# Moving weight sums, modulation products and weight splits in a two-layer transformer kernel

**Trace summary.** One profiled execution on the slowest core, in us unless ns is written; L12 is line 12 of the kernel. 1 busy time (PEld: TensorE's weight loads), 2 busy tenths in 40 slices (PEclk: granted clock), 3 DMA queues, 4 the chain that ended last, 5 costly groups with the idle time before them and its releaser, 6 DMA issues.

```text
span 2911.9 us, 36847 instructions
## 1 busy us (share of the span) xinstructions
PE 2754.0 (95%) x14456; PEld 2299.8 (79%) x14456; DVE 1728.8 (59%) x2539; ACT 1421.1 (49%) x2335; POOL 212.7 (7%) x259
## 2 busy tenths in 40 slices
PE   6999999989989999899899999999999999999998
PEld 4888886778877778788899878777667776788887
DVE  4478843436645546887989552784547644654434
ACT  4644434435635545767676444444546635433222
POOL 0023311011001000000000000321000000000000
PEclk9999999999999999999999999999999999999999
DMA  6322167098269134345566232224021220423232
GB/s 243 116 66 71 64 208 179 15 273 213 77 193 263 41 131 152 125 152 162 185 204 210 82 107 68 88 95 146 11 92 62 88 66 20 165 82 100 94 98 90
DMA packets 100022, 356.46 MB, mean 122 GB/s; under 512 B 11216, under 2 KB 11472, under 8 KB 98640
## 3 DMA queue, kind: packets, MB, share of 16 engines
q1 hardware_dynamic: 79936, 248.19, 25.5%
q0 software_dynamic: 19920, 105.99, 13.2%
HBM read 327.91 MB, written 84.94 MB: 142 GB/s over the span
## 4 chain that ended last, share of the span: by engine, by line
PE 41%; DVE 6%; ACT 3%; issue 2%; DMA 1%; SPq 0%; DVEq 0%; ACTq 0%
PE slot L860 35%; PE slot L1394 4%; DVE wl L2185 1%; PE slot L1361 1%; DVE ada_prod L2844 1%; DMA raw<-w_merge_dram 1%; ACT b_high L2024 1%; ACT ada_prod L1965 1%; DMA raw<-w_dram 0%; ACT wh L1511 0%; DVE b_low L2774 0%; DVE X L2794 0%; ACT UR L2046 0%; DMA SS<-g_kept 0%; PE slot L1071 0%
## 5 line engine op out<-in xcount | busy, mean ns | idle before, releaser
L860 PE MATMUL slot<-Hh,wh 128*128 128x512 f32 (+1 forms) x1872 | 701.3, 376 | 29.5 <-issue 11.8
L860 PE MATMUL slot<-Hh,wl 128*128 128x512 f32 (+1 forms) x1872 | 665.7, 357 | 0.0
L860 PE MATMUL slot<-Hl,wh 128*128 128x512 f32 (+1 forms) x1872 | 664.8, 356 | 0.0
L2185 DVE TENSOR_TENSOR wl<-raw,wh 128x1024 fp32r<-128x1024 f32 (+1 forms) x374 | 430.4, 1151 | 278.8 <-ACT wh L1511 276.2
L1511 ACT ACTIVATE wh<-raw 128x1024 fp32r<-128x1024 f32 (+1 forms) x374 | 366.5, 981 | 390.7 <-PE slot L860 237.8
L860 PEld LDWEIGHTS slot<-Hh,wh 128*128 128x128 f32 x1872 | 357.4, 191 | 85.2 <-issue 25.3
L860 PEld LDWEIGHTS slot<-Hh,wl 128*128 128x128 f32 x1872 | 356.2, 191 | 51.4
L860 PEld LDWEIGHTS slot<-Hl,wh 128*128 128x128 f32 x1872 | 357.9, 192 | 48.0 <-issue 6.0
L1394 PE MATMUL slot<-b_high,wh 128*128 128x384 f32 x784 | 270.3, 345 | 33.1 <-DVE wl L2185 19.6
L1394 PE MATMUL slot<-b_low,wh 128*128 128x384 f32 x784 | 267.1, 341 | 0.0
L1394 PE MATMUL slot<-b_high,wl 128*128 128x384 f32 x784 | 266.8, 340 | 0.0
(11 more groups left out here) (314 smaller groups left out, 4843.5 us busy)
## 6 DMA issues: line engine op xcount, KB each, us to landing
raw<-w_dram SPq DMA_DIRECT2D x190, 512.0 KB, 3.6
raw<-w_gate_dram SPq DMA_DIRECT2D x64, 512.0 KB, 3.5
raw<-w_sums SPq DMA_DIRECT2D x56, 512.0 KB, 3.6
ada_g_raw<-ada_dram POOLq DMA_DIRECT2D x55, 512.0 KB, 4.3
raw<-w_merge_dram SPq DMA_DIRECT2D x64, 256.0 KB, 3.7
w_sums<-w_dram POOLq DMA_DIRECT2D x14, 1024.0 KB, 11.3
w_sums<-w_sums POOLq DMA_DIRECT2D x14, 1024.0 KB, 8.4
ada_g_raw<-ada_dram SPq DMA_DIRECT2D x25, 512.0 KB, 4.5
```

The lines of the kernel that those rows point to most:

```text
L860: return pe.matmul(dst, lhsT, rhs, start=start, stop=stop)
L2185: dve.tensor_tensor(wl[to][:, 0:size, :], raw[p][:, 0:size, :], wh[to][:, 0:size, :].bitcast(f32), ALU.subtract).then_inc(low_done.sem, 1)
```

**Timings so far.**

| what | value |
|---|---|
| median time | 2919.35 us |
| the profiled execution's own time, its span | 2913.71 us, 2911.9 us |
| PE (TensorE) busy | 2754.0 us (95%) |
| DVE (VectorE) busy | 1728.8 us (59%) |
| ACT (ScalarE) busy | 1421.1 us (49%) |
| DMA moved | 356.46 MB, mean 122 GB/s |
| granted TensorE clock, mean | 0.983 of full |

**Task.**

```python
for l in range(DEPTH):                      # 2 layers, 512 latent + 256 context tokens, D_MODEL 1024
    mod   = split(silu(c)     @ ada_w[l] + ada_b[l], 6)     # modulation vectors, latent side
    mod_c = split(silu(c_ctx) @ ada_w[l] + ada_b[l], 6)     # context side
    h, hc = modulate(rmsnorm(x), mod[0], mod[1]), modulate(rmsnorm(xc), mod_c[0], mod_c[1])
    p, pc = h @ w_in[l], hc @ w_in[l]
    ya, yb, yg, yd = four token mixers (A, B: window + sink, C: gated linear, D)
    x = x + mod[2] * gated_merge([ya, yb, yg, yd], gates, w_branch[l], w_o[l])
    x = x + mod[5] * (relu(modulate(rmsnorm(x), mod[3], mod[4]) @ w1)**2 @ w2)
    # context side the same in the first layer; the second layer needs it only as keys and values
```

**Change tried.** It does four things. The weight sums' pieces are issued one per turn, a turn being one or three score tiles of branch A, B or D, two phases in each branch, the last phase in the block stage between modulation tiles. The 32 single-sided modulation products of the second layer leave the block stage for second-layer jobs; four more of the first layer's are done beside its output projection (two in a job there). In the block stage 3 + 16 products remain, in phases 0, 2, 4 and 6. And from job 3 of the block stage on, the weights of job i + 2 are split (ScalarE's `high`, VectorE's `low`) before, not after, the next operand (`step_high`, `step_low`).

```diff
             return (0, job) if job < N_FIRST else (1, job - N_FIRST)
 
         FIRST_BLOCK_TILE = sum(N_PROJ.values()) + KT
-        WEIGHT_SUMS = {"C": (), "A": (0, 1), "B": (2, 3, 4), "D": (5, 6)}
+        WEIGHT_SUMS = {"A": (0, 1), "B": (2, 3), "D": (4, 5)}
 
         def proj_slot_at(branch, n, p):
...
                 if jobs >= 2:
                     sp.wait_ge(low_done.sem, jobs - 1)
                 tile(src, raw, raw_full, jobs % 2, size)
-                if jobs - 1 in ADA_JOBS:
-                    ada_tile(ADA_JOBS.index(jobs - 1))
+                for t in ADA_OF.get(jobs - 1, ()):
+                    ada_tile(t)
                 jobs += 1
 
             def ada_tile(t):
 
-                if t == 0:
-                    sp.wait_ge(job_done.sem, 2)
+                if t in (0, ADA_SECOND):
+                    sp.wait_ge(job_done.sem, 2 if t == 0 else N_FIRST + 2)
                 sp.wait_ge(ada_read.sem, ADA_FIRST + max(t - 1, 0))
                 sp.dma_start(ada_g_raw[t % 2][:, :, :], w_ada[ADA_FIRST + t]).then_inc(ada_g_full[t % 2].sem, 16)
...
         @block_.gpsimd
         def _(pool):
             w = Counts(pool)
-            def modulation_tiles():
-
-                for t in range(ADA_EARLY, ADA_ALL):
-                    pool.wait_ge(ada_read.sem, ADA_FIRST + t - 1)
-                    pool.dma_start(ada_raw[t % 2][:, :, :], w_ada[ADA_FIRST + t]).then_inc(ada_full[t % 2].sem, 16)
-
-            def weight_sums(phase):
+            def modulation_tile(t):
+
+                pool.wait_ge(ada_read.sem, ADA_FIRST + t - 1)
+                pool.dma_start(ada_raw[t % 2][:, :, :], w_ada[ADA_FIRST + t]).then_inc(ada_full[t % 2].sem, 16)
+
+            def weight_sums(phase, turn):
 
                 def piece(ap):
                     return ap.rearrange("b p k n -> (b p) (k n)")
...
                         pool.wait_ge(lvl_done.sem, w.next(lvl_done, 2))
 
 
-                    if layer == 0:
-                        for phase in WEIGHT_SUMS[b]:
-                            weight_sums(phase)
+                    if layer == 0 and b != "C":
+                        paced_sums(b)
                     pool.wait_ge(y_low.sem, w.next(y_low, outputs(b, layer)))
                     if after != "M":
                         pool.wait_ge(gate_ready.sem, w.next(gate_ready, {"C": 2, "A": KT - 2 - SMALL_PIECES + GATES_FIRST}.get(b, KT)))
                         tables(after, layer)
-                        if layer == 0 and after == BRANCHES[-1]:
+                        if after == BRANCHES[-1]:
                             condition_rows()
                     else:
-                        if layer == 0:
-                            condition_rows()
+                        condition_rows()
                         per = KT // X_PIECES
                         for c in range(X_PIECES):
                             pool.wait_ge(gate_ready.sem, w.next(gate_ready, KT - GATES_FIRST + per if c == 0 else per))
...
                             src = xT if layer == 0 else x_kept
                             pool.dma_start(X[:, piece, 0:nq], src[:, piece, 0:nq]).then_inc(x_in[c].sem, 16)
                 if layer == 0:
-                    modulation_tiles()
+                    tiles = iter(range(ADA_EARLY, ADA_SECOND))
+                    for _ in range(N_GATE - ADA_EARLY + 2):
+                        modulation_tile(next(tiles))
+                    weight_sums(BLOCK_PHASES - 1, lambda: modulation_tile(next(tiles)))
+                    for t in tiles:
+                        modulation_tile(t)
 
 
         @block_.tensor
...
                         context_parts(0)
                     if i == 14:
                         squared_hidden(i - 1)
+                    if i > 2:
+                        high(n_job + i + 2)
                     if h == 0 and 2 <= i < N_BLOCK - 2:
                         step_high(i // 2 + 1)
-                    if i:
+                    if 0 < i <= 2:
                         high(n_job + i + 2)
                     if i == 2:
                         context_parts(HK)
...
 
             def begin_job(squares_before=None, between=None):
                 layer, n = place(jobs[0])
-                first_layer_product(layer, n)
+                tiles = ADA_OF.get(layer * N_FIRST + n, ())
+                for t in tiles[:1]:
+                    ada_product(t, ada_g_full[t % 2])
                 if n > 1 and n != EARLY + 1:
                     low(n + 1)
+                for t in tiles[1:]:
+                    ada_product(t, ada_g_full[t % 2])
                 if between is not None:
                     between()
                 if squares_before is not None:
...
                     for j, part in over:
                         later_low(part == last_part(layer) and j + 1 < LATER_GATES[layer][branch])
 
-            def first_layer_product(layer, n):
-
-                if layer or n not in ADA_JOBS:
-                    return
-                t = ADA_JOBS.index(n)
-                if n in (ADA_JOBS[0], FIRST_D, FIRST_FF - KT):
+            def ada_product(t, full):
+
+                if t in (0, ADA_OF[FIRST_D[0]][0], ADA_OF[FIRST_FF - KT][0], ADA_OF[N_FIRST + FIRST_D[1]][0], ADA_OF[N_FIRST + FIRST_FF - KT][0]):
                     dve.wait_ge(cs_back.sem, w.next(cs_back))
-                full = ada_g_full[t % 2]
                 dve.wait_ge(full.sem, w.next(full))
                 if t >= 2:
-                    dve.wait_ge(ada_summed.sem, w.next(ada_summed))
-                tile = ada_g_raw[t % 2][:, :, :].rearrange("p k n -> p (k n)").unsqueeze(1).to_broadcast([P, 2, D_MODEL])
-                dve.tensor_tensor(ada_prod[t % 2][:, :, :], cs_rows[:, :, :], tile, ALU.mult).then_inc(ada_read.sem, 1)
+                    dve.wait_ge(ada_summed.sem, t - 1)
+                n = ada_sides(t)
+                tile = ada_g_raw[t % 2][:, :, :].rearrange("p k n -> p (k n)").unsqueeze(1).to_broadcast([P, n, D_MODEL])
+                dve.tensor_tensor(ada_prod[t % 2][:, 0:n, :], cs_rows[:, 0:n, :], tile, ALU.mult).then_inc(ada_read.sem, 1)
 
             def add_bias(layer, first, end):
...
                         operand_sum(1, kind, phase)
                         for k in range(4, 7):
                             scale(KT + k)
+                    if i > 2:
+                        low(n_job + i + 2)
                     if h == 0 and 2 <= i < N_BLOCK - 2:
                         step_low(i // 2 + 1)
-                    if i:
+                    if 0 < i <= 2:
                         low(n_job + i + 2)
                     if i == 2:
                         scale(2 * KT - 1)
...
                         read(N_BLOCK - 1)
                         for k in range(2, HK):
                             hidden_low(k)
-                        dve.wait_ge(ada_summed.sem, ADA_ALL)
+                        dve.wait_ge(ada_summed.sem, ADA_SECOND)
                         done(dve.tensor_copy(mod[:, 0:ADA_FIRST, :], mod_next[:, 0:ADA_FIRST, :]))
                         modulation_ready(layer + 1, 0, ADA_FIRST, gain1, "norm1", MOD_SCALE1)
                         continue
...
                             hidden_low(1 - p, x - 1)
                         if final and x > KT:
                             add_squares(x - KT - 1, nq)
+                        if first:
+                            for t in ADA_OF.get(N_FIRST + n + x, ()):
+                                ada_product(t, ada_g_full[t % 2])
+                        if first and x == KT:
+                            dve.wait_ge(ada_summed.sem, ADA_ALL)
+                            add_bias(DEPTH - 1, MOD_GATE2, ADA_TILES)
                         if over:
                             first_half(2 * p, MOD_GATE2, nq)
                             continue
...
                     p = begin_job((k - 1, nq) if k else None)
                     if k % (KT // X_PIECES) == 0:
                         dve.wait_ge(x_in[k * X_PIECES // KT].sem, w.next(x_in[k * X_PIECES // KT]))
-                    if k == 0 and layer == 0:
+                    if k == 0:
                         add_bias(layer, MOD_GATE1, MOD_SHIFT2)
-                    elif k == 0:
-                        modulation_ready(layer, ADA_FIRST, ADA_TILES, gain2, "norm2", MOD_SCALE2)
                     add_to_x(k, 2 * p, MOD_GATE1, nq).then_inc(x_updated.sem, 1)
                 n = place(jobs[0])[1]
                 low(n + 1)
-                if layer == 0:
-                    dve.wait_ge(ada_summed.sem, MOD_GATE2 - ADA_FIRST)
-                    modulation_ready(layer, MOD_SHIFT2, MOD_GATE2, gain2, "norm2", MOD_SCALE2)
+                dve.wait_ge(ada_summed.sem, MOD_GATE2 - ADA_FIRST + layer * ADA_SECOND)
+                modulation_ready(layer, MOD_SHIFT2, MOD_GATE2, gain2, "norm2", MOD_SCALE2)
                 add_squares(KT - 2, nq)
                 first_half(2 * (n % 2), MOD_GATE1, nq, (n + 2,))
                 w.next(x_squared, 2)
```

(64 more changed lines are left out.)

**Effect.** Run time went down by 1.7%.

The changed kernel takes 2866.91 us (median of 4 runs, 2866.6 to 2872.72), the kernel before 2918.22 us (4 runs, 2910.87 to 2925.95): the ratio is 0.9829, 95% interval 0.98 to 0.9857, so 51 us less. The forecast was 2878 us, 2860 to 2902.

What follows compares the result with a forecast made beforehand. The reachable loss was placed in TensorE waiting for weight tiles behind weight sums, and in the block stage with VectorE busy. 2919 - 18 - 28 + 5 = 2878 us, between 2860 and 2902 in 8 of 10 cases.

Steps and rivals of the forecast that it cites:

- The sums hold up weight tiles: Around 620 and 870 us, weight tiles queue behind bursts of weight sums: some 23 us lost, 18 us counted as recovered.
- Spreading: Pacing the first layer's weight-sum pieces by score tiles spreads the same bytes over the attention stages, recovering 18 of 23 us.
- The block stage gains 28 us: Block stage, read from 1200 to 1400 us: 240 matmuls missing, about 41 us, of which 28 us counted as gained.
- The order keeps VectorE from idling for ScalarE's copy: Block stage: weights split before the operand, so VectorE no longer idles with a weight tile in hand; within the 28 us.
- 5 us exposed by the moved products: Four doubled products in the first layer's output projection and 32 single ones in the second layer add 5 us exposed.
- The rival: Nearly all moved products delay weight splits (56 us), half the gain arrives (23 us): about 2952 us; chance of slower 0.05.

**Why the prediction was right, and which terms were off.**

The main cause of the 51 us is that the weight sums' DMAs no longer run while merge jobs wait for weight tiles. With the pacing alone put into the kernel before it took 2891.1 us against 2919.4, 28 us less; with the pacing alone taken out of the changed kernel it took 2904.8 us against 2866.9, 38 us more. Bursts as dense as before, but issued from a branch's first score tile on, took 2870.1 us: the gain is of the place, not of the spacing. Put into the kernel before one after another, the pacing, the new order and the products' move gave 28, 16 and 9 us by the medians; taken out of the changed kernel one at a time, they cost 38, 3.5 and 9. The order's share is the least certain, as a part of its 16 us lies in the second layer, where it changes nothing.

**The sums hold up weight tiles: right in mechanism, too small by half.** The prediction saw TensorE short of matmuls around 620 and 870 us while the DMA engines were 0.87 to 0.99 busy, took three windows of 20 us, found 23 us there and counted 18. Measured from the same matmul to the same matmul, the four merges with the jobs behind them gave 37.0 us, 14.9 and 15.8 of them in the merges of A and B; two attention stages took 2.7 us longer, which is scatter, as another run of the same program up to there was as short as before. Tiles in A's merge landed in 11.8 us (median) before and 3.6 after. The term was too small for two reasons that the rows show. It left out a window of B's merge in which TensorE also fell short (the columns are those of the windows above):

```profile
840.00:860.00 20.00, 13.79 (x83) 12.11 (x81) 7.12 (x8) 2.85 (x4) 2.43 (x6) 0.97 0.97 358
```

And it took 107 matmuls per 20 us for full speed, read just behind a merge, where the merges of the changed kernel ran 90 in 15 and 95 in 16 us, some 120 per 20. At 120 the four windows miss 197 matmuls, 33 us (an estimate), against the 30.6 us measured in A and B. The merges of C and D gave 3.7 and 2.7 us more. In the jobs behind C's merge a burst was under way. In D's merge none was: the last piece of the kernel before was issued at 938.8 us and this merge began at 1057.9. With the bursts back where they had been D's merge took 39.3 us again, with the sums of the three branches kept in the attention stages 35.6 to 35.9. So the 2.7 us hang on where the sums are issued, by a way that is not shown.

The granted clock fell with the waits: 0.82 and 0.84 in the second halves of the merges of A and B, 1.00 in the changed kernel. The clock has two levels, 1.2 and 2.4 GHz, so 0.82 of 23 us is 8 us at the lower one (2 x 0.18 x 23). In A's merge TensorE started no matmul for 6.1 us from 606.9 and for 5.5 us from 622.9; the clock fell while it waited and was still low when it went on. The Trainium skill (DMA: Bandwidth & Descriptors, Queues, rings and completion order) says that each DMA engine takes turns between the queues that have work, a packet at a time. That fits a tile being slowed and not stopped by four pieces issued ahead of it, but not by how much: even turns between two queues would make 3.6 us into some 7 (an estimate), and the trace's 11.8 is more. No run here tests it further.

**Spreading was given as the way it works: wrong.** The prediction said that pacing "spreads the same bytes over the attention stages". In the changed kernel the copies of the second phase in A and D go out as a burst again, and only B's sixteen pieces are spaced throughout. With all of them as bursts in the attention the kernel took 2870.1 us against 2866.9, B's attention 178.1 against 179.2.

**The block stage gains 28 us: measured 22.1.** One part after another: the pacing puts 8.3 us on (461.5 to 469.7 with it alone), because the last phase's sums now run in the block stage, the new order takes 5.5 off (to 464.2) and the products' move 24.9 (to 439.3). By phase, each from its first matmul to the next one's, in us:

| phase | 0 | 1 | 2 | 3 | 4 | 5 | 6 |
|---|---|---|---|---|---|---|---|
| before | 78.0 | 67.3 | 67.6 | 69.4 | 58.2 | 60.7 | 60.3 |
| changed | 68.4 | 59.3 | 65.3 | 59.9 | 65.5 | 59.9 | 60.9 |
| all sums in early bursts | 68.5 | 59.2 | 62.2 | 59.9 | 62.2 | 59.9 | 60.9 |

The forecast was read from 1200 to 1400 us, in the first four phases, and these gave 29.3 us. What it missed is phase 4, which lost 7.3. The prediction named double products in phase 2 only, but six of them (2.28 us each) now stand in phase 4 as well, where ten single ones of 1.2 us stood: 4.0 us more even with all sums in early bursts. The other 3.3 us, and 3.1 in phase 2, are the last phase's sums, whose pieces go out from 1273.0 to 1321.5 us and at 1398.2 and 1409.4, in these two phases. The prediction had no term for them, 6.4 us in all (439.3 against 432.9). When those sums were moved into D's attention, the block stage took 431.4 us, but they reached into D's merge and the kernel took 2875.5 us.

**The order keeps VectorE from idling for ScalarE's copy: it moved the idling.** VectorE's waits for ScalarE's two copies in the block stage (total us, times, longest), before and then in the changed kernel:

```profile
DVE b_low L2774 <- ACT b_high L2024: 41.2, 25, 3.4
DVE wl L2185 <- ACT wh L1511: 6.7, 6, 1.8
```

```profile
DVE wl L2220 <- ACT wh L1547: 46.6, 26, 5.5
DVE b_low L2808 <- ACT b_high L2055: 3.2, 18, 0.4
```

It no longer waits for the operand's copy, but for the weights' copy in its place: 47.9 us in all before, 49.8 after. The changed kernel with the operand first had 64.8 us of these waits, so the order does take off 15 of them. TensorE gets little of it: it then waits 16.1 us of 20.8 for the operand's low part, where with the operand first it waited 23.7 us for the weights'. The order mostly picks which of the two is late.

**5 us exposed by the moved products: measured 17.** The output projection went from 71.8 to 77.4 us, with four jobs that now hold two double products (2.28 us on VectorE, about as much on ScalarE). The stretch from the block stage to the second MLP was 926 to 929 us in the five kernels with the 32 products there and 913 to 922 in the three without, so these cost between 4 and 16 us, 11.6 in the profiled pair. Up to 5.1 of the 11.6 us are clock (27.3 us at the lower level there, 17.1 before; an estimate at half speed), and one of the three kernels without the products had 27.3 us too. The largest pieces are D's merge of the second layer (27.9 to 33.9 us in the profiled pair, 28.7 to 33.4 in the others with products, 26.4 and 30.0 in the others without) and the output projection after it (47.4 to 49.8). In a kernel whose jobs are bound by TensorE on the whole, they are not bound by it everywhere. So moving the products is worth 8.6 us of the 51 by the medians, from 25 us in the block stage.

The rival, with all moved products exposed (56 us) and half of the gain lost, did not come: some 17 of the 56 were exposed, and the gain was larger than summed.

The sum by terms, forecast and measured in the profiled pair: merges -18 and -34.4 (37.0 less 2.7, before rounding), block stage -28 and -22.1, exposed +5 and +17.2; -1.6 before the change acts. Together -41 and -41, and the profiled pair differs by 41.0. That the sum met it is luck: one term was half of what it should be and another a third, and the errors cancelled. The medians moved by 10 us more, because the profiled execution before lies 4.5 us below its median and the changed one 5.8 above; what makes single executions differ so is not shown.

**What to carry to other kernels.**

Put large background DMAs under stages that load little per unit of time; in this kernel a burst there did no harm that showed. Look for the stage with the shortest jobs per tile loaded and keep it clear. What is issued behind such DMAs on the same engine comes late, so their order matters too.

Size a loss by the same instruction in two traces or against the undisturbed length of the whole stage, not by windows where idleness is seen, and take the undisturbed rate from the same kind of job. List where moved work goes as well as where it leaves: phase 4 here got longer. VectorE and ScalarE, where they took turns on a chain of products and sums, were relieved more by fewer products (24.9 us of the block stage) than by a new order (5.5 to 6.3).

**What the runs showed of the hardware.**

Weight tiles of 256 and 512 KB landed in a median of 11.8 us (14.0 at most) in place of 3.6 (6.8 at most) while GpSimd's 1 MB DRAM-to-DRAM pieces were under way, though SyncE issued them on another queue. In the block stage, two tile loads beside such pieces took 7.13 and 9.80 us (chain of the changed kernel, start and us):

```profile
1302.39 7.13 DMA raw<-w_dram
...
1311.99 9.80 DMA raw<-w_sums
```

The kernels with such bursts in their merges scattered over 15 us in four runs (before) and 19 in ten (pacing taken out), those without over 4 to 11 us in four. The numbers of runs differ, so this is a hint and not shown.
